# A hybrid HGRN2 and attention step with routed experts: moving the gate half and the modulation row in the turns between scan heads

### What does this kernel compute?

```python
mod = cond @ w_mod + b_mod                    # 6 * 1024 columns, for two conditionings
sh1, sc1, g1, sh2, sc2, g2 = jnp.split(mod, 6, axis=-1)
h = rms_norm(x, norm1_w) * (1.0 + sc1) + sh1
...
g = jax.nn.sigmoid((gl + b_gate))             # merge gates, gl = h @ w_in[:, gate columns]
o_h, s_new = hgrn2_branch(hq, hff, hfb, hi, hg, lb, hgrn_norm_w, s0)   # 4 heads, both directions
...
merged = g_h * (o_h @ w_bh) + g_a * (o_a @ w_ba)
x = x + g1 * (merged @ w_out)
h = rms_norm(x, norm2_w) * (1.0 + sc2) + sh2
x = x + g2 * ec_moe(h, router_w, w_gate, w_up, w_down)      # 16 experts
```

### Which lines change?

In the second and third turn the gate half (27, then 28) moves from behind the state products to the place ahead of the key transposes, and goes to pair 0 instead of pair 3. The modulation row (7, then 8) moves the other way, from ahead of the key transposes to behind the state products and ahead of "o", and goes to pair 3 instead of pair 0. The drain of the gate half takes the place on ScalarE, behind "q", that "modr" had. "modr" and "modc" move behind level 0 of the next head, and "modv", which stood behind that level already, now comes behind both of them. The first turn and all arithmetic stay as they were.

```diff
             for lv in range(LEVELS):
                 STEPS.append(("lev", h, lv))
+                if h >= 2 and lv == 0:
+                    STEPS += [("modr", 5 + h), ("modc", 5 + h)]
                 if (h, lv) in LEVEL_SPLITS:
                     split(*LEVEL_SPLITS[h, lv])
                 if lv == 2 and h:
                     STEPS.append(("oTe", h - 1))
+                if h >= 2 and lv == 0:
+                    STEPS.append(("modv", 5 + h))
                 if todo:
                     STEPS.append(todo.pop(0))
...
-                    if h >= 2:
-                        STEPS.append(("modv", 5 + h))
                     if h:
                         STEPS.append(("sqr", h - 1))
...
-            if h == 0:
-                half(24, 0)
-            elif h + 1 < H:
-                STEPS.append(("mod", 6 + h))
+            if h + 1 < H:
+                half((24, 27, 28)[h], 0)
             STEPS.append(("prep", h))
...
                 STEPS.append(("q", h + 1))
-                if h == 0:
-                    drain(24)
-                else:
-                    STEPS.append(("modr", 6 + h))
+                drain((24, 27, 28)[h])
...
             STEPS.append(("states", h))
             if h + 1 < H:
                 STEPS.append(("qs", h + 1))
-                k = (25, 27, 28)[h]
-                half(k, 3)
-                drain(k)
+                if h == 0:
+                    half(25, 3)
+                    drain(25)
+                else:
+                    STEPS.append(("mod", 6 + h))
...
             STEPS.append(("o", h))
             if h + 1 < H:
                 STEPS += [("pre", h + 1), ("diag", h + 1)]
-                if h:
-                    STEPS.append(("modc", 6 + h))
...
         def modpair(j):
-            return j // 2 if j < 4 else {5: 3, 6: 0, 7: 0, 8: 0, 9: 1, 10: 0, 11: 0}.get(j, 2)
+            return j // 2 if j < 4 else {5: 3, 6: 0, 7: 3, 8: 3, 9: 1, 10: 0, 11: 0}.get(j, 2)
```

### Where does the old version spend its time?

How to read it: one execution, slowest core, us unless ns; L and a number is a source line. 1 busy time by engine, 2 the same in 40 slices (tenths; PEclk the granted TensorE clock), 3 DMA queues, 4 the chain that set the end, 5 groups by cost and what they waited for, 6 DMA issues and landing times.

```text
span 1312.0 us, 18145 instructions
## 1 busy us (share of the span) xinstructions
PE 1235.7 (94%) x6817; PEld 915.1 (70%) x6817; DVE 995.6 (76%) x968; ACT 727.5 (55%) x769; POOL 341.1 (26%) x192
## 2 busy tenths in 40 slices
PE   7989999999998989779899899999999999999995
PEld 2667888888978876779776366666666666666663
DVE  3777425564267797878956889999999999999993
ACT  3322225555456758553312377777777777777771
POOL 1022001112000010100000002555656665555322
PEclk9989999999998989889998799999999999999998
DMA  8711521112331233044535499999999999999991
GB/s 311 260 54 53 191 78 55 56 48 66 98 108 48 70 92 127 25 172 172 194 142 204 158 402 401 393 392 385 391 384 390 383 388 385 390 383 390 394 361 31
DMA packets 111858, 296.06 MB, mean 226 GB/s; under 512 B 7092, under 2 KB 33076, under 8 KB 111800
## 3 DMA queue, kind: packets, MB, share of 16 engines
q1 hardware_dynamic: 108280, 284.25, 57.9%
q0 software_dynamic: 3520, 11.01, 3.6%
HBM read 278.47 MB, written 16.78 MB: 225 GB/s over the span
## 4 chain that ended last, share of the span: by engine, by line
PE 48%; DVE 2%; DMA 1%; ACT 1%; issue 0%; POOL 0%; DVEq 0%; ACTq 0%; POOLq 0%
PE ps L1750 15%; PE ps L1751 15%; PE ps L1752 15%; PE ps L1844 1%; PE ps L2071 1%; PE ps L2087 1%; DVE arena L1339 1%; PE ps L2033 0%; PE ps L2046 0%; DMA arena<-in_w_out_dram 0%; DMA arena<-xn_rows,arena 0%; ACT w_hi L940 0%; DVE arena L1594 0%; DVE arena L1590 0%; DVE w_lo L1215 0%
## 5 line engine op out<-in xcount | busy, mean ns | idle before, releaser
L1750 PE MATMUL ps<-w_hi,act_hi 128*80 128x512 f32 (+1 forms) x856 | 341.0, 398 | 10.1 <-DVE arena L1243 4.0
L1669 DVE TENSOR_TENSOR w_lo<-arena,w_hi 128x2048 fp32r<-128x2048 f32 x144 | 325.5, 2286 | 22.5 <-ACT w_hi L1169 17.6
L1751 PE MATMUL ps<-w_lo,act_hi 128*80 128x512 f32 (+1 forms) x856 | 337.5, 394 | 0.0
L1752 PE MATMUL ps<-w_hi,act_lo 128*80 128x512 f32 (+1 forms) x856 | 336.6, 393 | 0.0
L1169 ACT ACTIVATE w_hi<-arena 128x2048 fp32r<-128x2048 f32 x135 | 258.6, 1918 | 93.9 <-PE ps L1752 93.7
L1750 PE MATMUL ps<-act_hi,w_hi 128*128 128x320 f32 x576 | 185.3, 322 | 6.0 <-DVE w_lo L1215 3.0
L1750 PEld LDWEIGHTS ps<-w_hi,act_hi 128*80 128x80 f32 (+1 forms) x856 | 139.0, 162 | 71.8 <-DVE arena L1243 4.9
L1752 PEld LDWEIGHTS ps<-w_hi,act_lo 128*80 128x80 f32 (+1 forms) x856 | 138.9, 162 | 59.4 <-issue 0.7
L1751 PE MATMUL ps<-act_lo,w_hi 128*128 128x320 f32 x576 | 179.9, 312 | 0.0
L1752 PE MATMUL ps<-act_hi,w_lo 128*128 128x320 f32 x576 | 179.9, 312 | 0.0
L1751 PEld LDWEIGHTS ps<-w_lo,act_hi 128*80 128x80 f32 (+1 forms) x856 | 139.2, 163 | 55.4 <-issue 1.1
(11 more groups left out here) (220 smaller groups left out, 1732.6 us busy)
## 6 DMA issues: line engine op xcount, KB each, us to landing
arena<-in_w_exp_gate_dram SPq DMA_DIRECT2D x64, 1024.0 KB, 8.5
arena<-in_w_exp_up_dram SPq DMA_DIRECT2D x64, 1024.0 KB, 7.0
arena<-in_w_exp_down_dram SPq DMA_DIRECT2D x64, 1024.0 KB, 7.9
arena<-in_w_mod_dram SPq DMA_DIRECT2D x23, 1024.0 KB, 5.2
arena<-in_w_in_dram SPq DMA_DIRECT2D x18, 1024.0 KB, 5.8
arena<-in_w_in_dram SPq DMA_DIRECT2D x12, 512.0 KB, 5.2
gl_raw<-arena SPq DMA_DIRECT2D x32, 160.0 KB, 1.8
arena<-gl_raw SPq DMA_DIRECT2D x8, 640.0 KB, 10.3
```

What stands on the lines that cost most here:

```text
L1669: v.tensor_tensor(EWl[sl], eraw[slot], EWh[sl].bitcast(F32), ALU.subtract).then_inc(s_el, 1)
L1750: t.matmul(out, sh, mh, start=start, stop=False)
L1751: t.matmul(out, sh, ml, start=False, stop=False)
L1752: return t.matmul(out, sl, mh, start=False, stop=stop)
```

### How long did it take before?

| | |
|---|---|
| median of 3 runs | 1310.19 us (1309.8 to 1312.47) |
| profiled execution, its own time | 1313.82 us |
| span of the profile | 1312.0 us |
| mean granted clock of TensorE | 0.971 |
| TensorE busy | 1235.7 us, 94% |
| VectorE busy | 995.6 us, 76% |
| ScalarE busy | 727.5 us, 55% |

### Did it help?

The kernel needs nearly the same time, 0.16% more.

The change makes the kernel slower by a little: 1313.43 us as the median of 20 runs (1311.28 to 1316.51) against 1310.86 us for 20 runs of the kernel before; the ratio of the runs is 1.0016, with a 95% interval of 1.0010 to 1.0022. Measured again beside new runs of the kernel before, it gave 1.0013 (1.0004 to 1.0022). So the loss is 1.3 to 2.9 us, about what I had called "within 0.2%" (2.6 us), and about half or less of the 5.7 us of the forecast. The medians alone differ by 2.6 us, which lies inside that interval.

The account below looks back on a forecast made before the run. Turns between heads were taken as bound by chained waits, with TensorE becoming last ahead of level 0. Second turn 1.8 us plus third 3.9 us (0.7 + 3.2) gave 5.7 us on 1310.2: 1315.9 us, range 1310.0 to 1318.6.

Parts of the forecast that it names:

- within 0.2%: Whole kernel: a difference of up to 2.6 us, which can't be told from no change; chance 0.28.
- The schedule: Second turn: key transposes at about 461.6, state products at 464.75 behind a 2.06 us gap, TensorE without further wait to level 0.
- The price of a fall: Second and third turn: low clock behind the new gap ahead of the state products costs 3.2 us each.
- The loss lies between 2.5 and 3.35 us: Changed turns: bounds for one clock fall, from the first turn's loss and half of a 6.7 us low stretch.
- half clock until past 470: Second turn: sign of a right forecast, with state products of 3.4 us or more and the clock low past 470.
- I take the fall in both: Second and third turn: the clock falls in each, 1.8 and 3.9 us slower, 5.7 us together; chance 0.48.
- rival 2: The clock falls in one turn only: 1312.7 us for the second, 1312.7 to 1314.8 for the third; chance 0.22.
- rival 3: Falls in both turns and once more ahead of the projection behind the second: 2.8 us more, 1318.6 us; chance 0.10.
- the delay reaches the end whole: Behind head 3: output projection and experts start when this chain ends, so all 5.7 us add to the kernel's time.
- rival 1: The clock stays full in both turns: 1309.5 to 1311.6 us, no change; chance 0.16.

Follow-up runs that it names:

- Half of the row: The changed kernel with four of the eight products of modulation rows 7 and 8 left out, so it doesn't compute the layer: 1309.60 us, 0.9991 of before.
- drain later: The changed kernel with the drain of gate halves 27 and 28 behind ScalarE's moves of the transposed keys: 1312.62 us, 1.0009 of before.
- third turn alone: The kernel before with the change made in the third turn only, the second turn as before: 1312.78 us, 1.0024 of before.
- move and turning ahead: The changed kernel with the move and turning of the modulation row back ahead of level 0, behind the diagonal: 1319.80 us, 1.0060 of before.
- row in the gap: Against before: first half of the modulation row between key transposes and state products, second half behind these, move and diagonal ahead of "o": 1310.27 us, 0.9991.
- filled gap: The changed kernel with 13 unread products behind the key transposes of the second and third turn: 1314.04 and 1313.89 us, 1.0032 and 1.0014 of before.
- the two turns made alone: Two kernels, the change in only the second or only the third turn of the kernel before: 1312.76 and 1312.78 us, 1.0019 and 1.0024.

### Why was the prediction off?

**The schedule was right.** Counted from level 6, the key transposes had been worked out for 4.84 us and the state products for 7.99 us; the profile has 4.85 and 8.01 us. The gap is 2.07 us (2.06 forecast), the table load is out of the way, VectorE waits for TensorE's diagonal, TensorE is last ahead of level 0, and VectorE waits for the columns in the third turn. "Half of the row" and "drain later" showed that these waits set the turns, and in which order. The third turn at full clock cost 0.94 us, with 0.7 forecast; the difference is that the state products are 0.2 us longer from start to start ahead of the row (1.96) than they were ahead of the gate half (1.78), which the sum had not allowed for.

**The price of a fall was too high.** The forecast took 3.2 us, from a low stretch of 6.7 us as in the first turn and at the projection. The falls behind the new gap lasted 3.4 us each time and cost 1.6 us: the state products took 3.54 us in the second turn against 1.96 us at full clock, and the third turn made alone was 1.6 us longer with the fall than without. This is the term that was mis-sized. "The loss lies between 2.5 and 3.35 us" should have begun lower, since nothing said that a stretch has one length, and the sign "half clock until past 470" failed with it: the low clock ended at 468.4.

The length had been read from one execution. The first turn is the same code in all thirteen profiles, with the same gap of 2.06 or 2.07 us, and its clock stayed low for 6.8 us in three profiles (before, the change, move and turning ahead), for 3.4 us in seven, and not at all in three (third turn alone, drain later, row in the gap). Here are the change, the change again, and the third turn alone, whose state products took 2.02 us there instead of 3.75 us:

```profile
410.30:416.90 6.60, 4.90 (x22) 4.93 (x23) 5.89 (x10) 4.04 (x6) 0.43 (x1) 0.51 0.07 25
```

```profile
411.10:414.40 3.30, 3.30 (x16) 3.30 (x15) 3.02 (x9) 0.94 (x2) 0.52 (x1) 0.51 0.00 0
```

```profile
400.00:424.00 24.00, 20.51 (x190) 19.40 (x190) 19.34 (x24) 14.16 (x25) 0.98 (x1) 1.00 0.06 20
```

**The fall in the third turn was no rule.** "I take the fall in both" failed there. With the gap unchanged, at 2.06 or 2.07 us, the clock fell in the second turn in six profiles of six, where 0.31 or 0.34 us of idle stand ahead of the transposes, and in the third, where nothing stands ahead, in two of six. For these two turns that is rival 2, with a chance of 0.22: 1312.7 us for a fall in the second turn only, and 1313.4 us measured.

**Two errors made up for each other in the second turn.** Level 1 came 1.5 us later with 1.8 forecast. But level 0 stood 22.24 us behind level 6, where the forecast had 23.6 us, and from there to level 1 were 8.24 us instead of 7.1 us, because the clock was low once more at the projection. The forecast had full clock there; the clock fell at that place in all thirteen profiles, the one of before among them. Only rival 3 had this second fall. So the sum for that turn is no proof of its parts, and that rival 2's time comes near the measured one is in part luck.

The two turns of the profile add up to 1.51 + 0.94 = 2.45 us, and the medians differ by 1313.43 - 1310.86 = 2.57 us. That agreement is in part luck as well: against the shorter second turn of the same order (27.99 us) the sum would be 3.4 us. So it isn't shown that the delay reaches the end whole, as the prediction had it. The time lost is of the size of what the turns lose, and no more can be read from it.

The rule of the Trainium skill (TensorE: Matmul & The Clock Gate, section Why this matters for your kernels) that had stood behind rival 1 would have had no fall in either turn. The trace disagrees for the second turn, and for the third in two profiles of six.

**What stays open.** The filled gap took the fall out of the second turn and its profile was 1.4 us shorter there, but the kernel was not faster in two tries. Whether a fall costs its 1.6 us on average over executions, or is made up by falls that then come elsewhere, these runs don't settle. The mean granted clock over all executions was 0.9757 in both tries, against 0.9747 and 0.9754 for the two of the change. A fall of 3.4 us less in each execution would be 0.0013, by 3.4 / 2 / 1312 us; so part of what was taken out seems to have come back elsewhere, but the differences are hardly larger than their scatter. Nor do the runs settle why the two turns made alone cost more together than the whole change.

### What carries over to other kernels?

When two fillers of unequal length change places, do the sum for each gap apart: the long one has to stand where the most time is free, and a filler that is longer than the slack behind it turns a faster chain on the other engines into a wait for TensorE. Ask of each moved step which engine's queue it blocks while it waits, ScalarE's too: a 0.6 us move of a row placed ahead of the exponentials cost 6 us in these two turns. A filler can be cut to fit the gap, and a table load can be pulled ahead of a wait with one tiny instruction of the next function.

### What I had not expected of the hardware

The low clock behind a gap was not of one length at the same place: in the first turn of the change it lasted 6.8 us in one execution and 3.4 us in another, and other kernels had none there, with the same code and the same gap. Ahead of the projection of head 3 it was 482.1 to 485.5 in the change and 478.5 to 485.1 before. The same gap of 2.06 us ahead of the same instructions brought the clock down in one profile and not in another, so a forecast of it can only be a chance.

A table load is placed right behind the activation before it and does not wait for what its own activation waits for: in the change it ran at 467.46, 5 us ahead of the exponential. A load took 1.28 us, and where nothing else held the exponential back, in the version with the row in the gap, it started 1.30 us behind the load's start (469.53 to 470.83). The Trainium skill (ScalarE: Activation LUTs, section What ACT_TABLE_LOAD costs) gives about 1.28 us for the load, which these rows confirm, and about 1.4 us more for a drain, of which these rows show nothing.
